# Moving the sync queue's wait for the expert rows from the `kd` projection unit to the first modulation unit behind layer 0's experts

**Profile.** One profiled execution on the slowest core, in us unless ns is written; L12 is line 12 of the kernel. 1 busy time (PEld: TensorE's weight loads), 2 busy tenths in 40 slices (PEclk: granted clock), 3 DMA queues, 4 the chain that ended last, 5 costly groups with the idle time before them and its releaser, 6 DMA issues. The chain is left out here.

```text
span 1102.9 us, 9748 instructions
## 1 busy us (share of the span) xinstructions
PE 875.9 (79%) x3721; PEld 387.5 (35%) x3721; DVE 305.4 (28%) x661; ACT 182.2 (17%) x474; POOL 163.1 (15%) x210
## 2 busy tenths in 40 slices
PE   2699959988699977767937999895886888779783
PEld 1444425436333222222216544353543222223221
DVE  0269993113211000000016332646123100000002
ACT  0400124014100100000014112445221000000000
POOL 0200860120110111011022111201011000000001
PEclk9799969998699988889877999999896999898897
DMA  7972277257299999999976305410062999999993
GB/s 314 412 280 78 76 336 305 99 231 317 79 381 353 365 387 392 400 381 408 427 282 277 142 1 218 165 76 1 1 261 102 373 411 410 413 413 426 408 427 129
DMA packets 27347, 302.04 MB, mean 274 GB/s; under 512 B 3818, under 2 KB 4124, under 8 KB 10396
## 3 DMA queue, kind: packets, MB, share of 16 engines
q1 hardware_dynamic: 20304, 279.06, 62.6%
q0 software_dynamic: 6912, 22.20, 5.8%
q10 hardware_dynamic: 76, 0.02, 0.0%
HBM read 289.21 MB, written 12.06 MB: 273 GB/s over the span
## 5 line engine op out<-in xcount | busy, mean ns | idle before, releaser
L948 PE MATMUL bank<-ring,WORK 128*64 128x512 f32 x1088 | 276.2, 656 | 85.4 <-DMA ring<-in_gu_pack 48.1
L948 PEld LDWEIGHTS bank<-ring,WORK 128*64 128x64 f32 x1088 | 84.7, 150 | 251.2 <-issue 248.3
L1652 DVE SCALAR_TENSOR_TENSOR WORK<-WORK,bank 128x256 f32<-128x256 f32 x34 | 16.3, 481 | 443.3 <-ACT WORK L1216 443.3
L970 PE MATMUL bank<-ring,WORK 128*64 128x512 f32 x544 | 123.2, 595 | 1.7 <-ACT WORK L1221 1.7
L1704 DVE SCALAR_TENSOR_TENSOR WORK<-WORK,par 128x512 f32<-128x512 f32 x116 | 90.7, 860 | 0.0
L386 PE MATMUL bank<-ring,hT 128*128 128x512 f32 (+2 forms) x256 | 88.0, 499 | 0.7 <-ACT hT L1190 0.7
L860 PE MATMUL bank<-ring,B 128*128 128x512 f32 x192 | 83.8, 596 | 0.0
L807 PE MATMUL bank<-ring,cs 128*32 128x512 f32 x384 | 49.5, 662 | 17.8 <-DMA ring<-in_mod_pack 13.7
L970 PEld LDWEIGHTS bank<-ring,WORK 128*64 128x64 f32 x544 | 37.9, 137 | 71.0 <-issue 68.6
L1791 POOL DMA_INDIRECT WORK<-h_rows,smalli x24 | 22.5, 936 | 271.9 <-PE bank L928 166.3
L1221 ACT ACTIVATE WORK<-bank 128x256 f32<-128x256 f32 x34 | 13.0, 384 | 284.8 <-PE bank L955 284.8
(11 more groups left out here) (223 smaller groups left out, 803.1 us busy)
## 6 DMA issues: line engine op xcount, KB each, us to landing
ring<-in_gu_pack SPq DMA_DIRECT2D x64, 2048.0 KB, 18.5
ring<-in_down_pack SPq DMA_DIRECT2D x32, 2048.0 KB, 23.7
ring<-in_mod_pack SPq DMA_DIRECT2D x24, 2048.0 KB, 11.0
ring<-in_wout_pack SPq DMA_DIRECT2D x4, 2048.0 KB, 12.6
ring<-in_win_pack SPq DMA_DIRECT2D x3, 2048.0 KB, 25.9
y_rows<-WORK POOLq DMA_DIRECT2D x48, 128.0 KB, 11.5
ring<-in_oin_pack SPq DMA_DIRECT2D x3, 2048.0 KB, 11.8
h_rows<-B POOLq DMA_DIRECT2D x6, 512.0 KB, 3.0
```

The lines of the kernel that those rows point to most:

```text
L948: mm = pe.matmul(dst[ST * x:ST * x + ST, :], HG[s][:, k, :], slot(units[x])[:, k, :], start=k == 0, stop=k == KC - 1)
L970: mm = pe.matmul(bank[5 + s][ST * h:ST * h + ST, :], HET[s][:, f, ST * x:ST * x + ST], dn[:, x, f, 512 * h:512 * h + 512], start=u % 2 == ...
L1652: dve.scalar_tensor_tensor(out=T1[s], in0=SG[s], scalar=cwt[:, at:at + 1], in1=src[:, 0:DE], op0=ALU.mult, op1=ALU.mult).then_inc(sem(f"t1 ...
```

**Old kernel.**

| What | Value |
|---|---|
| median of three runs | 1103.62 us |
| the profiled execution's own time | 1104.37 us |
| its span in the trace | 1102.9 us |
| TensorE busy | 875.9 us (79%) |
| VectorE, ScalarE, GpSimd busy | 305.4, 182.2, 163.1 us |
| DMA | 302.04 MB, mean 274 GB/s |
| chain of waits, 593.7 to 683.5 us | TensorE throughout, nearly all line 386 |
| page row GB/s, slices 20 to 29 of 40 (27.6 us each) | 282 277 142 1 218 165 76 1 1 261 |
| page row DMA issues, `h_rows<-B`, 512 KB each | 3.0 us from issue to landing (median) |

**Reference program.**

```python
for i in range(DEPTH):                                  # two layers
    mod_l = (c_act @ mod_w[i] + mod_b[i]).reshape(b, N_MOD, 1, d)
    mod_c = (c_ctx_act @ mod_w[i] + mod_b[i]).reshape(N_MOD, d)
    hl = modulate(rms_norm(xl, norm_g[i, 0]), mod_l[:, 0], mod_l[:, 1])
    ...                                                 # layer 0: conv and pooling; layer 1: attention
    xl = xl + mod_l[:, 2] * yl
    h2l = modulate(rms_norm(xl, norm_g[i, 1]), mod_l[:, 3], mod_l[:, 4])
    ...                                                 # top 2 of 32 experts in 8 groups, for each token
    xc = xc + mod_c[5] * y2[:, :n_ctx]
    xl = xl + mod_l[:, 5] * y2[:, n_ctx:]
```

**Patch.** The wait of the sync queue for both pairs of row gathers now stands ahead of the first unit behind layer 0's experts, not ahead of `kd`. The order of the stream is as it was.

```diff
--- before.py
+++ after.py
@@ -769,7 +769,7 @@
                     tokens = a[("ctx", "x")[n - 3]][0].rearrange("(i p) d -> i p d", p=P)
                     for i in range(2):
                         sp.dma_start(X[:, 2 * (n - 3) + i, :], tokens[i]).then_inc(sem("x_in"), 16)
-                if u == ("oin", "kd"):
+                if u == ("mod", 1, 3, 0):
 
                     for i in range(2):
                         sp.wait_ge(sem(f"y_gathered_{i}"), 32)
```

**Predicted.** A serial chain between the layers bounds the end: mod(9)'s late weights delay the transposes by 14 us, minus 0.7 for VectorE, plus 0.5 for the clock, so 1103.6 + 13.8 = 1117.4 us, between 1114.0 and 1120.5.

**After the run.** Run time went up by 1.2%.

| | before | after |
|---|---|---|
| median | 1103.38 us (1102.71 to 1103.94, 4 runs) | 1116.24 us (1113.88 to 1118.83, 4 runs) |
| ratio after to before | | 1.0116, 95% interval 1.0096 to 1.0136 |
| the profiled execution's own time | 1104.37 us | 1118.83 us |
| its span | 1102.9 us | 1117.3 us |
| TensorE busy | 875.9 us | 880.9 us |

The kernel is slower by 12.9 us. The forecast was 1117.4 us in a range of 1114.0 to 1120.5. The profiled execution is the slowest of the four, 2.6 us over their median, and 1.0 us of its distance from before was there already when the last expert rows left ScalarE.

A forecast was written before the change was run, and what follows sets the result against it.

The forecast's parts named there:

- stores drain earlier by: Last expert-row stores between the layers: with 5.75 MB of weights out of their way, the chain gains 4.5 us.
- queue issues again: Sync queue after the last gather between the layers: issues weights again near 572.7 us, where before it was 577.3.
- both mod units complete, mod(9) starts: Two 2 MB weight units for mod(9), issued together after the gathers: complete at 584.9 us.
- mod(9) to the first square: From mod(9)'s matmuls to ScalarE's squares: 8.1 us as before, plus 0.5 for the lower clock.
- first square to first transpose: Norm of X between the layers: estimated 7 us with X complete, against 8.7 us before.
- first projection against before: Start of layer 1's projections: delayed by 13.8 us, from plus 14, minus 0.7 and plus 0.5.
- end: End of the kernel: the delay of 13.8 us should pass to it whole, giving 1117.4 us.
- a longer idle time at the lower clock: mod(9) on TensorE: starts after a longer idle time at the lower clock, costing plus 0.5 us.
- VectorE having less in its way: VectorE's work behind the first transpose: less in its way, minus 0.7 us.
- The wait for the weights: Load of mod(9)'s two 2 MB units: 12.2 us after the first issue, 0.4 plus the median 11.8.
- The rival: Second layer's expert loads do not depend on the delay and absorb it: 1099 us; faster by over 0.2% given 0.02.

**Why the prediction was right.**

mod(9) is the computation of layer 1's modulation vector 3: 32 matmuls on its weights, eight small ones, and ScalarE's copies of the results. The squares are ScalarE's, of the rows of X, for the norm; the transposes turn the normalized rows for the projections.

The main cause: the change delays the weights of mod(9) until the expert rows have been gathered, and mod(9) stands in fixed program order ahead of the squares on ScalarE and of the transposes on TensorE, though neither needs its result. The rows were ready at 579.8 us and the squares began at 594.93. With the change in place and only mod(9) moved behind both, the kernel took 1102.19 us against 1116.24 for the changed one and 1102.70 for the kernel before on that chip; with the two mod units released and only `ckv` and `ql` held, it took 1099.61 us. Those two runs show the cause; the time did not go to late projection weights. With only the squares put ahead of mod(9) on ScalarE, and mod(9) still ahead of the transposes on TensorE, it took 1107.65 us, so both orders count.

Point by point. Times after are less 1.0 us, which the profiled execution had lost already upstream.

| Step | forecast | measured |
|---|---|---|
| stores drain earlier by | 4.5 us | 5.3 us (7.52 to 2.25 of issue) |
| queue issues again | 572.7 | 571.7 |
| both mod units complete, mod(9) starts | 584.9 | 584.4 |
| mod(9) to the first square | 8.6 us | 9.5 us |
| first square to first transpose | 7 us | 4.8 us |
| first projection against before | +13.8 us | +12.5 us |
| end | +13.8 us | +12.9 us |

The mechanism and the size of the whole held; four terms did not.

- "I give the chain 4.5 us" for undisturbed stores was too little. Two kernels with mod(9) behind the squares and transposes, which differ in the queue's wait alone, show 5.3 us in the chain and 5.6 us in the whole time. The forecast leaned on 512 KB stores, which land in 3.0 us; these of 128 KB landed 2.2 to 2.7 us after their issue once no weights ran beside them.
- For "a longer idle time at the lower clock" plus 0.5 us was forecast, taken from no row; the 32 matmuls of mod(9) took 6.54 us against 4.92, plus 1.6. The reason was wrong as well. Before, they started at the lower clock too (0.54 from 560 to 565 us, below), and the clock rose in the middle of them; in the changed kernel it was still 0.50, that is 1.2 GHz, from 585 to 590 us and rose only near their end. The length of the idle time does not set this: with only `ckv` and `ql` held, the same matmuls took 6.52 us after 7.21 us of idle time, and with the change and the squares first on ScalarE 5.70 us after 29.72. Right behind the transposes, at 1.00, they took 3.64 us. What sets the moment of the rise stays open. The Trainium skill, "TensorE: Matmul & The Clock Gate", "What's actually happening", tells of a gate that sets the clock by how busy the array has been; the trace agrees in that the clock stood at 0.50 after each idle stretch and rose while matmuls ran.
- "With X complete I estimate 7" us from the first square to the first transpose, 1.7 less than the 8.7 before; it was 4.8, 3.9 less. The second square no longer waits for X (1.3 us). GpSimd's two small operations for the norm took 0.19 and 0.72 us instead of 1.17 and 1.59 (1.9 us with the step between them). VectorE, done with its additions, took up their result at once (0.7 us).
- VectorE having less in its way was to shorten the transposes by 0.7 us, also from no row; they took 7.4 us against 7.7, 0.3 less.

The stretches of the changed kernel around mod(9) (us; busy time of TensorE, weight loads, VectorE, ScalarE, GpSimd with counts; granted clock; DMA share; GB/s):

```profile
580.00:585.00 5.00, 0.00 (x0) 0.00 (x0) 0.00 (x0) 0.00 (x0) 0.00 (x0) 0.50 0.95 406
585.00:590.00 5.00, 4.58 (x24) 1.36 (x28) 0.00 (x0) 0.00 (x0) 0.00 (x0) 0.50 1.05 443
590.00:595.00 5.00, 3.01 (x20) 1.19 (x12) 0.00 (x0) 1.84 (x10) 0.00 (x0) 0.84 1.01 429
```

and of the kernel before:

```profile
560.00:565.00 5.00, 3.02 (x17) 0.89 (x21) 0.00 (x0) 0.00 (x0) 0.00 (x0) 0.54 0.85 348
565.00:570.00 5.00, 2.96 (x28) 1.38 (x20) 0.00 (x0) 1.89 (x9) 1.99 (x2) 1.00 0.18 37
```

Together: the weights complete 0.5 us early, mod(9) 0.9 us longer, the squares' way 2.2 us shorter, and the transposes gain 0.3 where 0.7 was forecast (0.4 longer), -0.5 + 0.9 - 2.2 + 0.4 = -1.4 us, which within rounding is the distance of the first projection from its forecast, 12.5 against 13.8. Without their signs these add up to 4.0 us; that they came down to 1.4 is luck.

The wait for the weights came out at its size: 12.5 us from the first issue to the landing of both units (572.67 to 585.17), 12.07 of it in the chain for their 4.19 MB, where 12.2 was forecast. The Trainium skill, "DMA: Bandwidth & Descriptors", "Anatomy of one DMA", has a fit for loads that GpSimd issues, 2.0 us plus the bytes at 436 GB/s, which would make an estimated 11.6 us of the pair taken as one load; the 12.07 us of the chain, for loads that the sync queue issued, are half a microsecond over that.

The delay passed to the end whole, as forecast: the first projection is 13.5 us later in the trace (607.2 against 593.7) and the span 14.4 us longer. The rival, that the second layer's expert loads would absorb it (1099 us), had no support: those loads are released by TensorE's progress through the ring, and the first of them was issued at 722.63 us against 709.15 before, 13.5 us later like the first projection.

**What to carry to other kernels.**

Before holding back a transfer to clear the way for a critical one, look not at who needs its data but at where the instruction that waits for it stands in each engine's fixed order: data that nothing reads for over 200 us (computed by 570 us, first read after 814 us in the kernel before) can still stop two engines. Hold back only the transfers behind that instruction (3.1 us gained here), or move the instruction first; in that order the same hold is worth 5.6 us against the kernel with the move alone. Small work that fills a wait is free only while it fits there: moved out into the open, mod(9) cost 5.1 us, so that move and hold together (1102.19 us) only came out level with the kernel before (1102.70 us).

**What the runs showed of the hardware.**

Bulk loads beside small stores stretch the stores' landing: with weights on the queues at 406 GB/s (555 to 560 us of the kernel before) each of the last four 128 KB stores landed 6.6 to 8.0 us after its issue, and they left 7.5 us in the chain. With `ckv` and `ql` held, 1.75 of 5.75 MB, they landed in 3.8 to 5.7 us and left 4.9. With all 5.75 MB held they landed in 2.2 to 2.7 us and left 2.3, the same within 0.05 us in all three kernels that held them. The Trainium skill, "DMA: Bandwidth & Descriptors", "Queues, rings and completion order", says that each DMA engine takes turns between its queue rows a packet at a time; the runs agree with stores that wait their turn, but do not show the turns.

Less expected: GpSimd's norm operations on 128x2 elements while VectorE adds and multiplies rows of 128x1024 with two inputs in SBUF, from the kernel before, 535 to 594 us:

```profile
580.93 1.17 POOL L1746 TENSOR_SCALAR small<-small 128x2 f32<-128x2 f32 x1 [8.48 <-ACT B L1161]
...
582.18 1.59 POOL L1747 TENSOR_TENSOR small<-small,cst 128x2 f32<-128x2 f32 x1
```

and with VectorE idle, from the changed kernel, 555 to 625 us:

```profile
597.26 0.19 POOL L1746 TENSOR_SCALAR small<-small 128x2 f32<-128x2 f32 x1 [29.11 <-ACT B L1161]
597.53 0.72 POOL L1747 TENSOR_TENSOR small<-small,cst 128x2 f32<-128x2 f32 x1
```

2.76 against 0.91 us for the same work. In all four kernels of the experiments VectorE was at its additions at that moment, and the two operations took 1.17 and 1.59 us again. For the second pair of rows the kernel before ran the same two operations in 0.26 and 0.69 us; VectorE was by then past its additions. The Trainium skill, "GPSIMD Engine Reference", "Specifications", names an SBUF interface shared with VectorE that is contended by VectorE instructions with two SBUF inputs; the trace agrees, though no run here varied that alone.
